# Token tiles in pairs in the k and v products of a hybrid decoder layer

**Profile.** One profiled execution on the slowest core, in us unless ns is written; L12 is line 12 of the kernel. 1 busy time (PEld: TensorE's weight loads), 2 busy tenths in 40 slices (PEclk: granted clock), 3 DMA queues, 4 the chain that ended last, 5 costly groups with the idle time before them and its releaser, 6 DMA issues.

```text
span 223.0 us, 2469 instructions; the slowest of 8 cores (220.1 to 223.0 us)
## 1 busy us (share of the span) xinstructions
PE 205.2 (92%) x944; PEld 123.6 (55%) x944; DVE 94.2 (42%) x195; ACT 78.0 (35%) x131; POOL 1.2 (1%) x5
## 2 busy tenths in 40 slices
PE   7099796999999999999999999886999999999991
PEld 2078584788844886877868776473333333333330
DVE  0364815999922951997421620006332222222212
ACT  2466447451743203733441335131132222222310
POOL 2000000000000000000000000000000000000000
PEclk9769999699999999999999999999799999999999
DMA  5999999999979996003702239999999999999922
GB/s 68 223 345 310 312 329 333 337 351 348 338 245 337 307 344 253 37 0 112 265 3 76 112 115 257 359 326 317 357 334 338 359 326 354 342 337 348 350 84 47
DMA packets 9963, 57.60 MB, mean 258 GB/s; under 512 B 1248, under 2 KB 1248, under 8 KB 3808
## 3 DMA queue, kind: packets, MB, share of 16 engines
q1 hardware_dynamic: 9952, 57.46, 78.3%
HBM read 57.19 MB, written 0.26 MB: 258 GB/s over the span
## 4 chain that ended last, share of the span: by engine, by line
PE 79%; DMA 10%; SPq 5%; DVE 2%; ACT 1%; issue 1%; DVEq 0%; ACTq 0%
PE ps L772 33%; PE ps L766 11%; PE ps L768 10%; PE ps L767 10%; DMA w_raw<-wt 10%; PE ps L822 3%; PE ps L805 3%; SPq L272 3%; PE ps L954 2%; PE ps L794 2%; PE ps L918 2%; SPq L275 1%; PE ps L1001 1%; DVE w_lo L541 1%; ACT w_hi L326 1%; SPq L299 1%
## 5 line engine op out<-in xcount | busy, mean ns | idle before, releaser
L766 PE MATMUL ps<-w_hi,h_hi 128*128 128x512 f32 x128 | 54.3, 424 | 8.9 <-DVE w_lo L556 5.3
L767 PE MATMUL ps<-w_lo,h_hi 128*128 128x512 f32 x128 | 51.9, 406 | 0.0
L768 PE MATMUL ps<-w_hi,h_lo 128*128 128x512 f32 x128 | 51.9, 406 | 0.0
L766 PEld LDWEIGHTS ps<-w_hi,h_hi 128*128 128x128 f32 x128 | 25.0, 196 | 19.0 <-issue 13.6
L768 PEld LDWEIGHTS ps<-w_hi,h_lo 128*128 128x128 f32 x128 | 24.9, 195 | 6.2
L767 PEld LDWEIGHTS ps<-w_lo,h_hi 128*128 128x128 f32 x128 | 25.2, 196 | 5.6
L772 PE MATMUL ps<-w_raw,h_by_dim 128*64 128x512 f32 x96 | 23.3, 627 | 0.0
L735 DVE TENSOR_TENSOR gate_and_up<-gate_and_up_low_rows,ps 64x512 f32<-64x512 f32 x11 | 7.5, 679 | 35.7 <-ACT gate_and_up_low_rows L482 35.7
L541 DVE TENSOR_TENSOR w_lo<-w_raw,w_hi 128x2048 fp32r<-128x2048 f32 x7 | 16.0, 2290 | 13.9 <-ACT w_hi L326 13.8
L482 ACT ACTIVATE gate_and_up_low_rows<-ps 64x512 f32<-64x512 f32 x11 | 6.5, 594 | 32.6 <-PE ps L772 32.6
L326 ACT ACTIVATE w_hi<-w_raw 128x2048 fp32r<-128x2048 f32 x7 | 13.4, 1912 | 12.0 <-DMA w_raw<-wt 12.0
(11 more groups left out here) (127 smaller groups left out, 210.9 us busy)
## 6 DMA issues: line engine op xcount, KB each, us to landing
w_raw<-wt SPq DMA_DIRECT2D x31, 1024.0 KB, 26.1
w_raw_h<-wt SPq DMA_DIRECT2D x6, 1024.0 KB, 14.0
w_raw_kt<-wt SPq DMA_DIRECT2D x3, 1024.0 KB, 26.0
x_by_dim<-xT SPq DMA_DIRECT2D x8, 256.0 KB, 8.1
x_by_token<-xtok SPq DMA_DIRECT2D x4, 512.0 KB, 15.8
w_raw_kn<-wt SPq DMA_DIRECT2D x2, 1024.0 KB, 19.6
w_raw_sq<-wt SPq DMA_DIRECT2D x2, 1024.0 KB, 19.9
w_raw_hi<-wt SPq DMA_DIRECT2D x2, 1024.0 KB, 18.2
```

The lines of the kernel that those rows point to most:

```text
L766: nc.tensor.matmul(ps[:, bank], HH[:, k, ts], hi, start=start, stop=False, skip_group_check=True)
L767: nc.tensor.matmul(ps[:, bank], HH[:, k, ts], lo, start=False, stop=False, skip_group_check=True)
L768: return nc.tensor.matmul(ps[:, bank], HL[:, k, ts], hi, start=False, stop=stop, skip_group_check=True)
```

**Old kernel.**

| what | before |
|---|---|
| time, median of 3 runs | 225.63 us |
| profiled execution, its own time | 224.75 us |
| span of its slowest core (cores 220.1 to 223.0) | 223.0 us |
| TensorE matmul busy | 205.2 us, 92% |
| VectorE busy / ScalarE busy | 94.2 us, 42% / 78.0 us, 35% |
| the three split matmuls, 128 of each | 54.3, 51.9 and 51.9 us |
| chain that ended last, by engine | PE 79%, DMA 10%, SP's queue 5% |
| TensorE's longest waits | 5.3 us (first low weights), 2.2 us (low weights of unit 2), 1.8 us (residual) |

**Reference program.**

```python
h = rms_norm(x, attn_norm)
mq, mk, mv, dq, dk, dv = split(h @ w_in)          # six times 512 columns
mq, mk, dq, dk = rope(rms_norm(each, per head))   # heads of 64
moba = causal attention, 8 heads (blocks of 256: every past block is chosen)
diff = (softmax(q1 k1) - lam * softmax(q2 k2)) @ v, 4 heads, then rms_norm * 0.8 (of 1 - lambda_init)
x = x + concat(moba, diff) @ w_out
h = rms_norm(x, ffn_norm)
x = x + (silu(h @ w_gate) * (h @ w_up)) @ w_down  # hidden 2816
```

**Modification.** Two token tiles are taken together, and for each step of the contraction the three products go over both tiles in turn, so that neighbouring matmuls write two banks. In the first part (unit 0) all four tiles are taken together. The functions `between(tt)` are called at new places: in the first unit of a product (`half == 0`) both calls of a pair stand ahead of it, in the second (`half == 1`) the second call stands after two of the pair's four steps. The number of matmuls is the same.

```diff
--- before.py
+++ after.py
@@ -759,13 +759,16 @@
                 cs = slice(at * COLS, (at + 1) * COLS)
                 return WHI[SPLIT_NO[u] % HI_SLOTS][:, cs], WLO[RAW_OF[u][0]][:, cs]
 
-            def token_rows(bank, tt, k, w, start, stop):
-
-                ts = slice(tt * P, (tt + 1) * P)
+            def token_rows(bank, tts, k, w, start, stop):
+
                 hi, lo = w
-                nc.tensor.matmul(ps[:, bank], HH[:, k, ts], hi, start=start, stop=False, skip_group_check=True)
-                nc.tensor.matmul(ps[:, bank], HH[:, k, ts], lo, start=False, stop=False, skip_group_check=True)
-                return nc.tensor.matmul(ps[:, bank], HL[:, k, ts], hi, start=False, stop=stop, skip_group_check=True)
+                for h, part in ((HH, hi), (HH, lo), (HL, hi)):
+                    for tt in tts:
+                        ins = nc.tensor.matmul(ps[:, bank + tt], h[:, k, tt * P:(tt + 1) * P], part,
+                                               start=start and h is HH and part is hi, stop=stop and h is HL,
+                                               skip_group_check=True)
+                        if h is HL:
+                            yield tt, ins
 
             def own_rows(side, bank, rows, w, start, stop):
 
@@ -779,13 +782,17 @@
             def kv_unit(u, half, bank, done, between):
 
                 ready(u)
-                for tt in range(TT):
-                    between(tt)
+                for tts in ((0, 1), (2, 3)):
+                    between(tts[0])
+                    if half == 0:
+                        between(tts[1])
                     for kk in range(4):
+                        if half == 1 and kk == 2:
+                            between(tts[1])
                         k = 4 * half + kk
-                        ins = token_rows(bank + tt, tt, k, parts(u, kk), k == 0, k == KT - 1)
-                    if half == 1 and tt < TT - 1:
-                        ins.then_inc(done, 1)
+                        for tt, ins in token_rows(bank, tts, k, parts(u, kk), k == 0, k == KT - 1):
+                            if k == KT - 1 and half == 1 and tt < TT - 1:
+                                ins.then_inc(done, 1)
                 ins.then_inc(w_used, 1)
 
             def turn_k(c, n):
@@ -833,8 +840,8 @@
                 pe.wait_ge(hl_s, k + 1)
                 pe.wait_ge(f_hi, k + 1)
                 pe.wait_ge(f_lo, k + 1)
-                for tt in range(TT):
-                    ins = token_rows(tt, tt, k, parts(0, k), k == 0, False)
+                for _, ins in token_rows(0, range(TT), k, parts(0, k), k == 0, False):
+                    pass
             ins.then_inc(w_used, 1)
             pe.wait_ge(hh_s, KT)
             pe.wait_ge(hl_s, KT)
```

**Estimate beforehand.** TensorE was taken to bound the kernel, with 79% of the chain that ended last. Terms 3.0 + 2.4 + 0.5 + 1.5 = 7.4 us, less some slack, gave 225.6 + 7 = 232.6 us, range 229 to 235.5.

**After the run.** Change in run time: +3.2%.

The kernel with the change takes 234.0 us against 226.67 us before, the medians of five executions each. In some executions, whatever the kernel, some cores have a lower granted clock (0.81 through the FFN in the two traces that show it); these two medians include such executions (two after, one before), but the ratio and every later total leave them out, so that two of the experiments keep one total, one (240.7 to 242.2 us in its four executions) keeps none, and all are read in the stretch of the trace ahead of the FFN. The ratio is 1.0315, with an interval of 1.0257 to 1.0373, so the kernel is about 3.1%, or 7.1 us, slower (0.0315 x 226.67). The ratio rests on 232.34, 232.4 and 234.0 us after and 224.34 to 226.76 us before. The profiled execution after took 232.4 us.

What follows compares the result with a forecast made beforehand.

Steps and rivals of the forecast that it cites:

- Alternating banks brings nothing: The 384 matmuls: no bank penalty shows in unit 0 (0.23 us across banks, 0.24 us inside), so 0 was taken.
- The rival: Matmul step falls from 234 to 213 ns, 8 us, giving about 224.5 us; chances 0.04 over 1% faster, 0.06 within 1%.
- First gap 3.0 us: Second v product, hook 1: TensorE idles about 3.0 us before turning probabilities 2 and 3, waiting for VectorE's turner.
- Second gap 2.4 us: Second v product, hook 3: TensorE idles 2.4 us for ScalarE's four copies of k, no longer covered by twelve matmuls.
- Late evacuation of v 0.5 us: At the end, two evacuations of v instead of one follow the last matmuls: 0.5 us.
- Low clock 1.5 us, counted once: Matmuls slowed by the low clock after idle time: 1.5 us lost, counted once for the two new gaps.
- twice the term: The two new gaps: a fair chance that the 1.5 us low-clock loss comes twice.
- Some slack in the loads behind takes a little back: Loads behind the gaps: some slack was subtracted from the 7.4 us sum, leaving 7 us added.

**Why the prediction was right.**

The prediction was 7 us slower, 232.6 us in a range of 229 to 235.5 us; the kernel became 3.15% (7.1 us) slower and takes 234.0 us. The main cause is where the attention work stands in the second v product: with two calls ahead of each pair TensorE reaches the turning of probabilities 2 and 3 (the matmuls that transpose them) 3.0 us before VectorE is done, and scores 4 (the first of the moba scores) 2.2 us before ScalarE is, and its clock falls behind the first gap. All of that lies between the turning of q and the differential output, which grew from 35.1 to 43.0 us. With the work put back in the middle of the pairs, banks still alternating, that stretch is 35.1 us again and the kernel takes 0.9977 (0.9945 to 1.0009) of the time before. With the old order of matmuls and only the calls paired the stretch took 42.0 to 43.6 us. So the mechanism was right; the size of one term was not, and that the sum came out so close was in part luck, as the points show.

Point by point:

- *Alternating banks brings nothing.* Right. The forecast read it from a place where the kernel before already changed banks at every third matmul, and the step was 0.23 us across banks and 0.24 us inside one. After the change 42 matmuls in a row start 0.234 us apart, the same pace. The rival was that alternating banks brings this step down to 213 ns; it did not move. The Trainium skill, in "TensorE: Matmul & The Clock Gate", section "Wait — 56ns, not 53.3ns?", gives 426.7 ns from start to start for 512 columns cold (1.2 GHz) and 215.7 ns warm (2.4 GHz); here the step at the low clock agrees (0.43 us), the one at the granted clock of 1.00 does not (0.234 us), and the measurement decides.
- *First gap 3.0 us.* Measured 3.01 us, ended as forecast by VectorE's turner (the scaled matrix that the turning multiplies by). Before the change twelve matmuls stood in front of the turning and covered that time.
- *Second gap 2.4 us.* Measured 2.20 us with the first gap and 2.36 us without it. The four copies of k on ScalarE that scores 4 needs take 2.06 us, and no matmul stands beside them any more.
- *Late evacuation of v 0.5 us.* Measured 0.3 us: the wait grew from 0.8 to 1.1 us. This term belongs to the pairs themselves, as two banks end almost at once; with the old order and only the calls paired the wait was 0.8 us. The Trainium skill, in "Perfetto Trace Analysis", section "Matmuls", asks that independent groups rotate through the banks so that the evacuation of one overlaps the matmuls of the next; the trace agrees in a small way, for two groups that end together leave 0.3 us more of evacuation uncovered.
- *Low clock 1.5 us, counted once.* This term was mis-sized. It was taken from one earlier place, where 2.19 us of idle time cost 1.5 us; behind 3.0 us it cost 1.7 us on three cores and 3.2 to 3.3 us on five, 2.7 on average. It was right that it comes behind one gap only: with both gaps there the clock fell behind the first. The forecast gave a fair chance to twice the term, once for each gap; on five cores about twice came, but behind the first gap alone. With 12 spare matmuls in the first gap the turning behind it went from 3.18 back to 2.00 us, which shows that the idle time is its cause.
- *Some slack in the loads behind takes a little back.* Little of this shows. On average 1.0 us came back at the end, and about 0.2 us of it fits: before the change two of eight cores waited 0.26 and 0.51 us for weight loads near the end (their last stretch is 0.5 and 0.9 us longer than the shortest), after it none did. But with spare matmuls in the first gap, a kernel almost as late there, six cores waited for such loads, so that the change freed them is not shown. The other 0.8 us came from elsewhere: in the trace before, a wait of 1.8 us for the residual is followed by slow matmuls on four of eight cores (the first 16 records of the FFN take 5.0 to 5.4 us there, 3.65 us on the other four), and in the trace after on none. With the attention work back in the middle of the pairs the clock falls behind that wait on all eight cores, and the stretch from the moba output to the end is 73.8 us or more, against 72.1 us after. So this varies between the traces; whether the change has a part in it is open.

So the sum was met better than its parts, which was luck: the clock cost 1.2 us more than its term, the second gap and the evacuation 0.2 us less each, and 1.0 us came back at the end, most of it for another reason than the one named.

**What to carry to other kernels.**

Work that waits for another engine was placed between matmuls at a distance that covers that engine's time; whoever regroups the matmuls must count, for each such wait, the matmuls that now stand ahead of it. Two calls that come together are a warning sign: in the second pair here the later call needed the copies of what the earlier one had just turned. If the regrouping is wanted, split each call into its wait for a free buffer, which must stand ahead, and its work, which can stay where it was; here that brought the kernel back to 0.9977 of its time before.

**What was not expected.**

- Whether a gap of a given length is followed by the low clock differs among the cores of one execution: behind the gap of 2.2 to 2.4 us ahead of scores 4 it fell on none of eight cores in the changed kernel, on five with spare matmuls in the gap of 3.0 us before it, on seven with that earlier gap taken away. Behind the wait of 1.8 us for the residual it fell on four before the change, on none after it, and on all eight with the attention work back in the middle of the pairs.
- Where it fell it cost about 1.6 us behind a gap of 2.4 us and 1.7 to 3.3 us behind one of 3.0 us, so a gap that the row of waits prices at 3.0 us cost up to 6.3 us in the stretch.
- At a granted clock of 1.00 the split matmuls step by 0.234 us for 512 columns, at half the clock by 0.43 us. The slow step is one column a clock (512 / 1.2 GHz = 427 ns); by that count, an estimate, the fast one would be 213 ns. What adds the 21 ns was not found; the banks do not.
